# Large matmuls on plain float32 operands instead of three float32r matmuls on high and low parts

## The edit

w_hi, w_lo, h_hi, h_lo, hidden_hi and hidden_lo are gone, and with them all copies and subtractions that made them. Each k-step of a large product is one float32 matmul that reads the ring slot and h, y or hidden directly; TensorE itself frees the slot. The ring has six slots, which the experts use too. The inner layer of an FFN is held whole (22 tiles), so there is one pass of down products and one addition into x. VectorE writes h directly; the mixers' outputs go to a buffer y apart from h, so that h for the next stage is written while the out products run.

```diff
-NSLOT = 3
-SUB = SLOT // 2
-NSUB = 3
-MOE_SLOTS = 6
-HID_TILES = 12
...
-FFN_PARTS = ((0, HID_TILES // 2), (HID_TILES // 2, FF // CW))
...
-            w_hi = sbuf("w_hi", [P, NSUB, SUB], F32R, split_)
-            w_lo = sbuf("w_lo", [P, NSUB, SUB], F32R, split_)
-            h_hi = sbuf("h_hi", [P, KD, T], F32R, split_)
-            h_lo = sbuf("h_lo", [P, KD, T], F32R, split_)
...
+        h = sbuf("h", [P, KD, T])
+        y = sbuf("y", [P, KD, T])
+
+        with ExitStack() as s_:
+            hidden = sbuf("hidden", [P, KF, T], F32, s_)
+            ffn_tiles = sbuf("ffn_tiles", [P, 13 * T], F32, s_)
...
-            h_moe = sbuf("h_moe", [P, KD, T], F32, s_)
-            moe_ring = sbuf("expert_ring", [P, MOE_SLOTS, SLOT], F32, s_)
...
-        def split_hi(e, w, key):
-            for p in range(done_pieces["hi"], through(key)):
-                i, a, n, _ = plan.pieces[p]
-                w.wait_ge(*slot_full(i))
-                if p >= NSUB:
-                    w.wait_ge(*at("piece_used", p - NSUB))
-                e.activation(w_hi[:, p % NSUB, 0:n], ring[:, i % NSLOT, a:a + n], ACT.Copy,
-                             bias=0.0, scale=1.0).then_inc(*up("weights_hi", p))
-                done_pieces["hi"] = p + 1
-
-        def split_lo(e, w, key):
-            for p in range(done_pieces["lo"], through(key)):
-                i, a, n, ends = plan.pieces[p]
-                w.wait_ge(*at("weights_hi", p))
-                e.tensor_tensor(w_lo[:, p % NSUB, 0:n], ring[:, i % NSLOT, a:a + n], w_hi[:, p % NSUB, 0:n].bitcast(F32),
-                                ALU.subtract).then_inc(*up("weights_lo", p, also=[("slot_read", i)] if ends else []))
-                done_pieces["lo"] = p + 1
-
-        def pe_product(e, w, key, hi, lo, ready, over=PRODUCT_BANKS):
+        def pe_product(e, w, key, src, ready, over=PRODUCT_BANKS):
 
             two = [banks.take(b, (*key, n)) for n, b in enumerate(banks.cycle(2, over))]
             k0, last_k = 0, sum(n for _, n in plan.of[key]) // CW - 1
-            for p, width in plan.of[key]:
+            for i, width in plan.of[key]:
                 kn = width // CW
-                w.wait_ge(*at("weights_lo", p))
+                w.wait_ge(*slot_full(i))
                 for n, (out, free) in enumerate(two):
                     for s in free:
                         w.wait_ge(*s)
@@ -484,14 +444,12 @@
                         c = slice((k - k0) * CW + n * P, (k - k0) * CW + n * P + P)
                         for s in ready(k):
                             w.wait_ge(*s)
-                        e.matmul(out, w_hi[:, p % NSUB, c], hi[:, k, :], start=k == 0, stop=False)
-                        e.matmul(out, w_hi[:, p % NSUB, c], lo[:, k, :], start=False, stop=False)
-                        m = e.matmul(out, w_lo[:, p % NSUB, c], hi[:, k, :], start=False, stop=k == last_k)
-                    used = [("piece_used", p)] if n else []
+                        m = e.matmul(out, ring[:, i % NSLOT, c], src[:, k, :], start=k == 0, stop=k == last_k)
...
-            return lambda k: [at("h_lo", v, k)]
-
-        def gain_of(v):
-            if v == 7:
-                return None
-            name = ("ffn1_norm", "mix_norm", "ffn2_norm")[v % 3]
-            return name, v // 3 * KD
-
-        def dve_gain(e, w, v, d, t, ready):
-            name, a = gain_of(v)
+            return lambda k: [at("h", v, k)]
+
+        def dve_gain(e, w, v, d, ready):
+            name, a = ("ffn1_norm", "mix_norm", "ffn2_norm")[v % 3], v // 3 * KD
             for s in ready:
                 w.wait_ge(*s)
-            e.tensor_scalar(t, x[:, d, :], W(name, a + d, a + d + 1), None, ALU.mult).then_inc(*up("x_gained", v, d))
-
-        def act_h_hi(e, w, v, d, t, ready=()):
-            w.wait_ge(*at("x_gained", v, d))
-            for s in ready:
-                w.wait_ge(*s)
-            e.activation(h_hi[:, d, :], t, ACT.Copy, bias=0.0, scale=1.0).then_inc(*up("h_hi", v, d))
-
-        def pool_h_lo(e, w, v, d, t):
-            w.wait_ge(*at("h_hi", v, d))
-            e.tensor_tensor(h_lo[:, d, :], t, h_hi[:, d, :].bitcast(F32), ALU.subtract).then_inc(*up("h_lo", v, d))
+            e.tensor_scalar(h[:, d, :], x[:, d, :], W(name, a + d, a + d + 1), None, ALU.mult).then_inc(*up("h", v, d))
...
+            for j in range(FF // CW):
+                pe_product(e, w, ("gate", f, j), h, h_ready(v))
+                if j == 0:
+                    pe_stat(e, w, v)
+                if f == 0:
+                    pe_mod(e, w)
+                pe_product(e, w, ("up", f, j), h, h_ready(v))
+                if f == 0:
+                    pe_mod(e, w)
+            for j in range(D // CW):
+                pe_product(e, w, ("down", f, j), hidden, lambda k: [at("hidden", f, k // 2, k % 2)])
...
+                    e.tensor_tensor(hidden[:, 2 * j + n, :], product_bank("up", f, j, n), s, ALU.mult).then_inc(
+                        *up("hidden", f, j, n, bank=[("up", f, j, n)]))
...
-            for half, (p, width) in enumerate(plan.of["mix", layer, "v"]):
-                w.wait_ge(*at("weights_lo", p))
+            for half, (i, width) in enumerate(plan.of["mix", layer, "v"]):
+                w.wait_ge(*slot_full(i))
                 kn = width // T
                 for t, (out_, free) in enumerate(got):
                     for s in free:
                         w.wait_ge(*s)
                     for k in range(kn):
-                        kk, c = half * kn + k, slice(k * T, (k + 1) * T)
-                        e.matmul(out_, h_hi[:, kk, tok(t)], w_hi[:, p % NSUB, c], start=kk == 0, stop=False)
-                        e.matmul(out_, h_hi[:, kk, tok(t)], w_lo[:, p % NSUB, c], start=False, stop=False)
-                        m = e.matmul(out_, h_lo[:, kk, tok(t)], w_hi[:, p % NSUB, c], start=False, stop=kk == KD - 1)
-                ends = half == KD // kn - 1
-                m.then_inc(*up("piece_used", p, also=[("v_product", layer)] if ends else []))
+                        kk = half * kn + k
+                        m = e.matmul(out_, h[:, kk, tok(t)], ring[:, i % NSLOT, k * T:(k + 1) * T], start=kk == 0,
+                                     stop=kk == KD - 1)
...
+                e.activation(y[rows_of(i), 2 + i // 2, :], banks.of(("sb_out", layer, i))[rows_of(i), :], ACT.Copy,
+                             bias=0.0, scale=1.0).then_inc(*up("sb_y", layer, i, bank=[("sb_out", layer, i)]))
...
-                    m = e.matmul(b, turned[blk % 2][:, tok(4 * half + k)], moe_ring[:, slot, k * T:(k + 1) * T],
+                    m = e.matmul(b, turned[blk % 2][:, tok(4 * half + k)], ring[:, slot, k * T:(k + 1) * T],
```

More of the change, by code:

```diff
@@ L7 @@
 F32 = mybir.dt.float32
-F32R = mybir.dt.float32r
 U32 = mybir.dt.uint32
@@ L23 @@
 SLOT = KD * CW
-NSLOT = 3
-SUB = SLOT // 2
-NSUB = 3
-MOE_SLOTS = 6
-HID_TILES = 12
+NSLOT = 6
 HEAD = 64
@@ L273, in ffn_weights @@
         n_mod = 0
[L274 to L286, removed]
-                    n_mod += 1
+        for j in range(FF // CW):
+            for what, w in (("gate", w_in[j]), ("up", w_in[FF // CW + j])):
+                yield (what, f, j), w, SLOT
+                if f == 0:
+                    yield ("mod", n_mod), io["w_mod"][n_mod], SLOT
+                    n_mod += 1
+        for j in range(D // CW):
+            for k0 in range(0, KF, KD):
+                k1 = min(k0 + KD, KF)
+                yield ("down", f, j), w_out[j, :, k0 * CW:k1 * CW], (k1 - k0) * CW
+            if f == 0 and j % 2:
+                yield ("mod", n_mod), io["w_mod"][n_mod], SLOT
+                n_mod += 1
     for layer in range(DEPTH):
@@ L291, in weight_order, with slot_of @@
         for j in (0, 1, 2, 3, 4, 5):
-            yield "split", ("mix", layer, j), io["mix_w_in"][layer, j], SLOT
+            yield ("mix", layer, j), io["mix_w_in"][layer, j], SLOT
         for k0 in (0, SLOT):
-            yield "split", ("mix", layer, "v"), io["mix_v"][layer, :, k0:k0 + SLOT], SLOT
+            yield ("mix", layer, "v"), io["mix_v"][layer, :, k0:k0 + SLOT], SLOT
         for j in (8, 9, 10, 11):
-            yield "split", ("mix", layer, j), io["mix_w_in"][layer, j], SLOT
+            yield ("mix", layer, j), io["mix_w_in"][layer, j], SLOT
         for j in range(D // CW):
-            yield "split", ("mix_out", layer, j), io["mix_w_out"][layer, j], SLOT
+            yield ("mix_out", layer, j), io["mix_w_out"][layer, j], SLOT
         yield from ffn_weights(2 * layer + 1, io["ffn2_in"][layer], io["ffn2_out"][layer])
     for j in range(7):
-        yield "split", ("in2", j), io["w_in2"][j], SLOT
-    yield "raw", ("ukv",), io["w_ukv"], MLA_HEADS * P
-    yield "raw", ("uq",), io["w_uq"], 2 * MLA_HEADS * QK
+        yield ("in2", j), io["w_in2"][j], SLOT
+    yield ("ukv",), io["w_ukv"], MLA_HEADS * P
+    yield ("uq",), io["w_uq"], 2 * MLA_HEADS * QK
     for j in range(D // CW):
-        yield "split", ("out2", j), io["w_out2"][j], SLOT
+        yield ("out2", j), io["w_out2"][j], SLOT
```

(196 more changed lines are left out.)

208 lines of the change are left out of this document (42 added, 166 removed).

## The program it belongs to

```python
# first block, twice:
x = x + 0.5 * ffn(rms_norm(x, ffn1_norm), w_in, w_out)   # w_in 1024 x 5632, w_out 2816 x 1024, silu(gate) * up
x = x + mixer(rms_norm(x, mix_norm))                     # conv, stick-breaking heads, retention; w_out 1024 x 1024
x = x + 0.5 * ffn(rms_norm(x, ffn2_norm), w_in, w_out)
# second block, once:
h = x * (1.0 + sc1) + sh1                                # sh, sc, gt: silu(c) @ w_mod + b_mod
y = hybrid_mixer_2(h, ...)                               # in projection, MLA, gated delta rule, pooling, out projection
x = layer_norm_2(DEEPNORM_ALPHA * x + (1.0 + gt1) * y, ln1_g, ln1_b)
h = x * (1.0 + sc2) + sh2
y = hierarchical_moe(h, ...)                             # 32 experts, 2 for each token
x = layer_norm_2(DEEPNORM_ALPHA * x + (1.0 + gt2) * y, ln2_g, ln2_b)
```

## Where the time went without the edit

| what | value |
|---|---|
| time, median of 3 runs | 3137.67 us (3129.93 to 3145.89) |
| profiled execution, its own time | 3139.4 us |
| span of the profile | 3136.9 us |
| mean granted TensorE clock | 0.948 |
| busy: TensorE / VectorE / ScalarE / GpSimd | 2848.0 / 1305.6 / 898.0 / 555.5 us |
| chain that ended last | TensorE 75%, VectorE 10%, DMA 6%, ScalarE 4% |
| large products in the chain (L487, L488, L489) | 18% each |
| DMA over the span | 117 GB/s |
| DMA in the slices of the experts | 262 to 364 GB/s |

### Profiler output for the unedited kernel

How to read it: one execution, slowest core, us unless ns; L and a number is a source line. 1 busy time by engine, 2 the same in 40 slices (tenths; PEclk the granted TensorE clock), 3 DMA queues, 4 the chain that set the end, 5 groups by cost and what they waited for, 6 DMA issues and landing times.

```text
span 3136.9 us, 29104 instructions
## 1 busy us (share of the span) xinstructions
PE 2848.0 (91%) x11814; PEld 2089.7 (67%) x11814; DVE 1305.6 (42%) x1878; ACT 898.0 (29%) x1259; POOL 555.5 (18%) x522
## 2 busy tenths in 40 slices
PE   6899899987999999999998899998986778799995
PEld 4777688645888888888874578887733565344442
DVE  4655543553433343333347343333347544311114
ACT  3222232334322242223324433232335123111112
POOL 4111130222210232012104132021100310000001
PEclk9999999988999999999999999999988878899997
DMA  5333332101222232222320022323210000699993
GB/s 213 138 149 145 151 141 94 54 1 54 94 88 102 86 114 88 101 94 90 133 83 1 27 94 81 108 84 126 71 40 0 1 1 0 262 359 364 364 349 126
DMA packets 60682, 366.43 MB, mean 117 GB/s; under 512 B 6626, under 2 KB 6626, under 8 KB 23938
## 3 DMA queue, kind: packets, MB, share of 16 engines
q1 hardware_dynamic: 48400, 316.95, 28.2%
q0 software_dynamic: 7248, 30.17, 2.6%
q10 hardware_dynamic: 4898, 17.42, 1.4%
HBM read 339.87 MB, written 24.64 MB: 116 GB/s over the span
## 4 chain that ended last, share of the span: by engine, by line
PE 75%; DVE 10%; DMA 6%; ACT 4%; POOL 2%; issue 2%; SPq 0%; POOLq 0%; DVEq 0%; ACTq 0%
PE psum L487 18%; PE psum L488 18%; PE psum L489 18%; PE psum L2400 6%; PE psum L2422 3%; DMA ring<-ffn_in 3%; DVE ffn_tiles L598 3%; DMA expert_ring<-moe_in 2%; POOL mix L1221 1%; PE psum L814 1%; DVE w_lo L469 1%; PE psum L829 1%; PE psum L802 1%; PE psum L2388 1%; ACT w_hi L461 1%
## 5 line engine op out<-in xcount | busy, mean ns | idle before, releaser
L487 PE MATMUL psum<-h_hi,w_hi 128*128 128x512 f32 x2032 | 811.4, 399 | 92.7 <-DVE w_lo L469 59.1
L469 DVE TENSOR_TENSOR w_lo<-ring,w_hi 128x1024 fp32r<-128x1024 f32 x358 | 461.5, 1297 | 841.0 <-ACT w_hi L461 841.0
L488 PE MATMUL psum<-h_lo,w_hi 128*128 128x512 f32 x2032 | 802.7, 395 | 0.0
L489 PE MATMUL psum<-h_hi,w_lo 128*128 128x512 f32 x2032 | 801.7, 395 | 0.0
L461 ACT ACTIVATE w_hi<-ring 128x1024 fp32r<-128x1024 f32 x358 | 368.9, 1038 | 886.0 <-PE psum L489 687.4
L487 PEld LDWEIGHTS psum<-h_hi,w_hi 128*128 128x128 f32 x2032 | 388.9, 191 | 188.7 <-issue 69.3
L488 PEld LDWEIGHTS psum<-h_lo,w_hi 128*128 128x128 f32 x2032 | 389.5, 192 | 82.3 <-issue 2.4
L489 PEld LDWEIGHTS psum<-h_hi,w_lo 128*128 128x128 f32 x2032 | 388.7, 191 | 82.4
L487 PE MATMUL psum<-hidden_hi,w_hi 128*128 128x512 f32 x704 | 274.2, 390 | 0.6 <-DVE w_lo L469 0.6
L489 PE MATMUL psum<-hidden_hi,w_lo 128*128 128x512 f32 x704 | 273.9, 389 | 0.0
L488 PE MATMUL psum<-hidden_lo,w_hi 128*128 128x512 f32 x704 | 273.9, 389 | 0.0
(11 more groups left out here) (377 smaller groups left out, 2707.6 us busy)
## 6 DMA issues: line engine op xcount, KB each, us to landing
ring<-ffn_in SPq DMA_DIRECT2D x88, 1024.0 KB, 4.9
expert_ring<-moe_in SPq DMA_DIRECT2D x64, 1024.0 KB, 10.6
ring<-ffn_out SPq DMA_DIRECT2D x32, 1024.0 KB, 4.9
expert_ring<-moe_down SPq DMA_DIRECT2D x32, 1024.0 KB, 7.7
ring<-w_mod SPq DMA_DIRECT2D x24, 1024.0 KB, 7.0
ring<-mix_w_in SPq DMA_DIRECT2D x20, 1024.0 KB, 4.9
block_rows<-moe_tiles ACTq DMA_DIRECT2D x32, 512.0 KB, 8.9
ring<-ffn_out SPq DMA_DIRECT2D x16, 512.0 KB, 3.5
```

Source lines behind the costliest of these rows:

```text
L469: e.tensor_tensor(w_lo[:, p % NSUB, 0:n], ring[:, i % NSLOT, a:a + n], w_hi[:, p % NSUB, 0:n].bitcast(F32), ALU.subtract).then_inc(*up("we ...
L487: e.matmul(out, w_hi[:, p % NSUB, c], hi[:, k, :], start=k == 0, stop=False)
L488: e.matmul(out, w_hi[:, p % NSUB, c], lo[:, k, :], start=False, stop=False)
L489: m = e.matmul(out, w_lo[:, p % NSUB, c], hi[:, k, :], start=False, stop=k == last_k)
```

## A guess before measuring

The prediction took TensorE to bound the kernel where the change acts (its chain 75% TensorE): 3137.7 + 524 for the float32 matmuls - 75 for waits and clock = 3587 us, range 3,530 to 3,640.

## Timing with the edit

The edit cost 12.6% of the run time.

The changed kernel took 3532.53 us (median; 3528.73 to 3537.67) against 3138.6 us for the kernel before, measured beside it: a ratio of 1.1257, 95% interval 1.1224 to 1.1291. That is 394 us more, where 449 us had been forecast; the time lies at the low edge of the range.

The account below looks back on a forecast made before the run.

Parts of the forecast that it names:

- The reading that led there: Large products: 178 float32r matmuls in 40 us, 0.674 us a step; experts' float32 call, two records, 0.86 us.
- The step price: Large products: one float32 matmul costs 0.187 us more than three float32r ones; times 2,800 steps, 524 us more.
- The waits: TensorE's waits before large products and the clock loss: 75 us comes off the time.
- The first FFN: First FFN: most of TensorE's waits, largely for w_lo, go with the clock loss, about 50 us off.
- The other stages: Shorter handovers of h and the start of the second mixer: about 25 us more off.
- The copies: w_hi and w_lo copies, 369 and 461 us busy, run beside TensorE; only their waits count.
- The deeper ring: Weight ring: gives nothing, as DMA was at a share of 0.25 and 0.41 in these stretches.

## Review

### Why the prediction was right, and where its sum was off

- **The main cause: one float32 matmul holds TensorE longer than three float32r ones.** In undisturbed stretches at granted clock 1.00 a float32 matmul of 128x128 against 128x512 takes 0.858 us (528 of them, one FFN, in 453.20 us), three float32r ones 0.681 us (0.227 us from start to start). The kernel has 2,800 such steps, so 2,800 x 0.177 = 496 us. The changed kernel with only three float32r matmuls a step put back took 3036.2 us instead of 3532.5, 496 us less; the kernel before with only the single float32 matmul put in took 3581.4 us instead of 3134.2, 447 us more. With both runs the form is shown to be the cause, not the ring, the buffers or the one-part FFN. That the first run meets 496 so exactly is luck: 0.227 is rounded, and by whole FFNs (454.1 us after, 359.9 before) the sum would be 499.
- **The reading that led there was right.** The mean of one record, 399 ns, times three gives 1.2 us and would have made the change look 0.3 us a step cheaper. Records overlap, and a float32 matmul leaves two. The prediction instead counted records in a stretch without idle time, and took the float32 price from the experts' product, which was float32 already; that gave the true order of the two prices before anything was run.
- **The step price was slightly too high.** The prediction had 0.861 us for a float32 matmul less 0.674 us for three float32r ones, 0.187; the traces give 0.858 - 0.681 = 0.177. The 0.674 came of dividing a window's length by its records, of which one had begun before the window. Over 2,800 steps the excess is about 27 us of the 55 us by which the forecast was too high.
- **The waits were undersized.** The prediction took off 75 us; 3138.6 + 496 - 3532.5 = 102 us came off. The two traces, compared stage by stage, give 106. The first FFN gave 41 us where 50 were named. The other stages gave about 64 where 25 were named: the start of the kernel 15.5 us, the first mixer in its two layers 19.7 and 12.9 us, the second mixer and the experts 17.0 us. The start was not in the sum at all. The prediction put the 59.1 us of TensorE's waits for w_lo largely in the first FFN, but 29.0 of them were one wait ahead of the very first product, where h and the first weights were split; without the split that product began after 12.9 us instead of 29.0.
- **Two errors pointed the same way.** A step price too high and waits too small both made the forecast too long, by 55 us together; the time lies 2.5 us inside the range of 3,530 to 3,640. The mechanism was right, but that the range held was close.
- **Half of the waits would have gone without the new structure.** With all the copies kept and only the matmul made longer, 49 of the 102 us disappeared: in the first FFN TensorE, waiting at clock 0.91 before, ran without a stop at 1.00, since ScalarE and VectorE now made their copies in time. A bottleneck that gets slower hides its suppliers' lateness.
- **The copies were mostly hidden work.** VectorE lost 529 us and ScalarE 453 us of busy time, but in FFNs without modulation no time came back: the second and third FFN grew by 94.1 and 94.2 us, as much as 528 steps of 0.178 us. Only the waits, and the low clock in the stretches with waits, counted, as predicted.
- **The deeper ring gave nothing,** as predicted: with weights loaded three slots ahead instead of six the kernel took 3533.1 us.
- **Nor is the early h visible in the total:** with h written only after the out products the kernel took 3533.4 us, and TensorE's wait for h grew from nothing to 1.3 us in each first mixer. What these mixers gained lies in waits and clock: in the first of them TensorE stood idle for 18.8 us instead of 31.7 at a granted clock of 0.96 instead of 0.93. The wait ahead of the out products fell from 8.0 us to 1.4, and 4.7 us of waits for h's low part went. No run took the y buffer and the missing split apart.

The Trainium skill ("FP8 and Floating Point Precision", section "TensorE Precision Notes") says that a true FP32 matmul makes four passes through the array. No row here counts passes, but the time agrees as far as it can: a float32 matmul takes 858 ns, 3.8 times the 227 ns of a float32r one; by that page a pass would be 858 / 4 = 215 ns, an estimate. By that, and if a float32r matmul is one pass, three explicit passes replaced by a built-in four is what the change did.

### What to carry to other kernels

Before operands are left to the wide type, price one matmul in each form by the distance from start to start, or by the records in a stretch without idle time, never by the mean of one record; and look how many records a call leaves. A split into high and low parts whose copies run on idle engines beside TensorE is worth keeping, where its precision is enough, while its matmuls together are shorter than the wide type's. Engines relieved of work bring back only what the bottleneck waited for: here about 100 us, of 1,190 us of busy time taken from three engines (529 of VectorE, 453 of ScalarE, 208 of GpSimd).

### What the hardware showed that was not expected

- One float32 matmul is not a whole number of float32r ones. A float32r matmul with 512 columns starts every 227 ns, a float32 one every 858 ns: 50 ns less than four float32r ones would take (908 ns). It loses only because three are enough. Why the float32r ones stand that far apart was not tried. The Trainium skill ("TensorE: Matmul & The Clock Gate", section "Wait — 56ns, not 53.3ns?") gives the distance between warm matmuls as the columns over 2.4 GHz plus about 2.5 ns, 215.7 ns for 512 columns. The float32r ones here lie 11 ns above that; a quarter of the float32 one, 215 ns, is near it.
- Weight loads follow the records. With the change there are two loads to a step instead of three: 94 loads and 17.8 us of PEld busy in the window from 1240 to 1280 us, inside an FFN before and after, where there were 177 and 33.1 us, at about 190 ns for one load either way.
- The one-part FFN has a small price of its own. The modulation vectors (sh, sc, gt) are summed by VectorE in the first FFN. Before, VectorE was done with the last sum at 401 us, ahead of the second part's down products, which ended at 449 us. With one part the last two sums come with the down products that close the FFN. TensorE's timeline there, in the changed kernel, with start us, length us, what, and the idle time before it:

```profile
478.91 1.40 PE L562 MATMUL psum<-common_tables,ffn_tiles 128*128 128x1 f32 x12
485.27 1.01 PE L562 MATMUL psum<-common_tables,ffn_tiles 128*128 128x1 f32 x4 [4.96 <-DVE ffn_tiles L540]
486.14 15.83 PE L447 MATMUL psum<-h,ring 128*128 128x512 f32 x32
```

  TensorE waits 5 us for VectorE's sum, and the window from 480 to 520 us has a granted clock of 0.91. The first FFN is 472.2 us long in the changed kernel; with float32 matmuls, but the copies kept and the FFN in two parts, it was 464.8 us, without this wait. The 5 us wait returns with three float32r matmuls in the one-part FFN. No run changed the parts alone.
